# The stages of a convolution, FFN and attention kernel in another order, and the high and low parts of the values as one operand of 128 columns

### What is the reference?

```python
# layer 0: convolution module, then FFN
h = rms_norm(x, g_mix[0])
u = h @ w_pw1 + b_pw1                      # 1024 -> 2048
g = a * sigmoid(gate)                      # a, gate: the halves of u
c = depthwise_conv(g, width 31, causal) + b_dw
x = x + silu(layer_norm(c)) @ w_pw2 + b_pw2
h = rms_norm(x, g_ffn[0])
x = x + (silu(h @ w_gate) * (h @ w_up)) @ w_down      # 1024 -> 2816 -> 1024
# layer 1: attention in windows (16 heads, 4 key and value heads of 64), then FFN
q, k, v = split(rms_norm(x, g_mix[1]) @ w_qkv)        # q and k normed per head
s = q @ k.T * SCALE - slope * distance                # own chunk of 64 and the 2 before
p = exp(s - m) / (sum(exp(s - m)) + exp(sink - m))
x = x + (p @ v) @ w_o
x = x + ffn(rms_norm(x, g_ffn[1]))                    # as in layer 0
```

### What was edited?

The values' high and low parts lie side by side in one operand of 128 columns (`vt`). A product with it gives the high part's result on 64 partitions and the low part's on the other 64; ScalarE copies one half (`out_part`), VectorE adds the other (`out_sum`), and the high and low parts of the sum are then formed as before, from the sum. The low part now also meets the low part of the probabilities. Besides that, stages stand in another order. In a projection that is the first to meet new activations, all products with the high parts come first, then the low weights, then the low activations. The norm of A at the start runs between the products of the first projection, with parameters in two loads and dummy matmuls ahead (`keep_busy`). A's convolution alternates between two pairs of PSUM banks, with the joins of one tile inside the next, and gives 9 taps of 31 instead of 10 to ScalarE and GpSimd. Tables of ScalarE's functions are loaded ahead of the waits, and TensorE adds the last channel to the channel sum. The diff, cut to its core:

```diff
-NP = {"A": 10, "B": 10}
+NP = {"A": 9, "B": 10}
...
+def conv_order(h):
+
+
+    own = [[(p, q) for q in range(NQ[h])] for p in range(KD)]
+    if h == "B":
+        return sum(own, [])
+    out, ends = [], []
+    for p in range(KD):
+        out += own[p][:6] + ends + own[p][6:-2]
+        ends = own[p][-2:]
+    return out + ends
+
+
+CONV = {h: conv_order(h) for h in "AB"}
...
-        want = 0 if s < 2 else 1 if s in (5, 6) else 6 if s < 5 else 7
+        want = 0 if s < 2 else 2 if s in (5, 6) else 6 if s < 5 else 8
         new = KD * NQ["A"] if s == len(SEQ1) - 1 else done + want
-        new = min(new, glu * NQ["A"])
+        while any(p >= glu for p, _ in CONV["A"][done:new]):
+            new -= 1
...
+def products_a(s):
+
+    return 0 if s < 2 else min(KD * NP["A"], 2 * (s - 1) if s < 6 else 8 + 3 * (s - 5))
+
+
+def products_b(j):
+
+    return min(KD * NP["B"], NP["B"] * (j + 5) // NQ["B"]) if j else 0
...
-            vth = sb("vth", [P, 7, 2 * P], F32R, c)
-            vtl = sb("vtl", [P, 7, 2 * P], F32R, c)
+            vt = sb("vt", [P, 7, 4, P], F32R, c)
...
+        def v_part(w, rows, t0, t1, gp):
+
+            return vt[rows, t0:t1, 2 * gp:2 * gp + 2, HD * w:HD * (w + 1)]
...
+        RINGS = [(0, 4), (4, 4), (6, 2)]
...
+            def proj(h, key, ev, n, last=True, mid=None, ahead=None):
+
+                new = ev and waited.get(h, 0) < h_need(ev, KD - 1)
                 take(key, h)
                 out = parts(key)
-                pe.wait_ge(w_hi, n + 1)
+
+                def product(wt, src, k, start=False, stop=False):
+                    for o, c0, w in out:
+                        ins = nc.tensor.matmul(o, wt[n % 2][:, P * k:P * (k + 1)], src[h][:, k, c0:c0 + w],
+                                               start=start, stop=stop)
+                    return ins
+
                 for k in range(KD):
-                    if ev:
-                        wait_h(h, ev, k)
-                    for src in (hi_[h], lo_[h]):
-                        for o, c0, w in out:
-                            ins = nc.tensor.matmul(o, whi[n % 2][:, P * k:P * (k + 1)], src[:, k, c0:c0 + w],
-                                                   start=(k == 0 and src is hi_[h]), stop=False)
-                if last:
-                    ins.then_inc(whi_free, 1)
+                    if ahead is not None:
+                        ahead(k)
+                    if k == 0:
+                        pe.wait_ge(w_hi, n + 1)
+                    if new:
+                        pe.wait_ge(h_hi[h], h_need(ev, k))
+                    ins = product(whi, hi_, k, start=(k == 0))
+                    if not new:
+                        ins = product(whi, lo_, k)
+                if not new and last:
+                    whi_done(ins, n)
                 if mid is not None:
                     mid()
                 pe.wait_ge(w_lo, n + 1)
                 for k in range(KD):
-                    for o, c0, w in out:
-                        ins = nc.tensor.matmul(o, wlo[n % 2][:, P * k:P * (k + 1)], hi_[h][:, k, c0:c0 + w],
-                                               start=False, stop=(k == KD - 1))
+                    ins = product(wlo, hi_, k, stop=(not new and k == KD - 1))
+                if new:
+                    for k in range(KD):
+                        wait_h(h, ev, k)
+                        ins = product(whi, lo_, k, stop=(k == KD - 1))
                 ins.then_inc(pfull[place[key][0]], 1)
...
+            def keep_busy(n):
+
+                for _ in range(n):
+                    nc.tensor.matmul(ps[:, 7, 0:P], ident[:], ones_d[:], start=True, stop=True)
+
+            def half_a(k):
+
+                if k >= KD:
+                    return
                 b = take(("xn", k), "A", 1 - k % 2)
                 for t in range(4):
-                    pe.wait_ge(diag_ready, t + 1)
+                    pe.wait_ge(diag_a, t + 1)
                     ins = nc.tensor.matmul(ps[:, b, P * t:P * (t + 1)], stage[t][:, P * k:P * (k + 1)],
                                            diag[:, t, :], start=True, stop=True)
                 ins.then_inc(pfull[b], 1)
+
+            def other_params():
+                pe.wait_ge(params_in, 16 * 4)
+                b = take(("par", 1), "A", 1)
+                for z in range(2):
+                    ins = nc.tensor.transpose(ps[:, b, 248 + 120 * z:248 + 120 * (z + 1)],
+                                              R[0:120, P * (3 + z):P * (4 + z)], ident[0:120, 0:120])
+                for z in range(2):
+                    ins = nc.tensor.transpose(ps[:, b, 124 * z:124 * (z + 1)], R[0:124, P * (1 + z):P * (2 + z)],
+                                              ident[0:124, 0:124])
+                ins.then_inc(pfull[b], 1)
...
+            keep_busy(10)
...
+            keep_busy(14)
+            half_a(0)
+            half_a(1)
...
+                     ahead=(lambda k: half_a(k + 2)) if s == 0 else None)
+
+
+            b = take(("lm", "A"), "A")
+            pe.wait_ge(csummed, KD - 2)
+            nc.tensor.matmul(ps[:, b, :], ones_d[:], csum[:, 0:512], start=True, stop=False)
+            pe.wait_ge(c_ready, KD)
+            nc.tensor.matmul(ps[:, b, :], ones_d[:], gx["A"][:, ORDER["A"][-1], 0:512], start=False, stop=True
+                             ).then_inc(pfull[b], 1)
             proj("B", ("a", "B", 1), "mix0", load(("a", 1)))
             square_mean("lnA", lambda k: pe.wait_ge(sq_ready, k + 1))
+            keep_busy(24)
...
-                    pe.wait_ge(o_lo, u)
+                    pe.wait_ge(o_sum, u)
                 pe.wait_ge(pt_lo, u + 1)
+
                 if beta < 8:
                     for z, (r, slot) in enumerate(keys):
-                        for w, (v, p) in enumerate(((vth, pth), (vth, ptl), (vtl, pth))):
-                            ins = nc.tensor.matmul(ps[0:HD, 6, 0:256], v[:, slot, HD * g:HD * (g + 1)],
-                                                   p[:, 256 * z:256 * (z + 1)], start=(z == 0 and w == 0),
-                                                   stop=(z == len(keys) - 1 and w == 2))
+                        for w, p in enumerate((pth, ptl)):
+                            ins = nc.tensor.matmul(ps[:, 6, 0:256], vt[:, slot, g, :], p[:, 256 * z:256 * (z + 1)],
+                                                   start=(z == 0 and w == 0), stop=(z == len(keys) - 1 and w == 1))
...
-                        down(l, h, G - 1)
-                if (l, h) == (1, "A"):
-                    norm_mean("ffn1B")
+                        down(l, h, G - 1, (lambda: norm_mean("ffn1B")) if (l, h, G) == (1, "A", NG - 1) else None)
...
             def factor(ev):
                 i, h = EV.index(ev), ev[-1]
                 key = ("mean", ev)
+                nc.scalar.preload_act_table_set("natural_log_exp_and_others")
                 full(act, key)
...
+                if ev[:2] == "ln":
+                    nc.scalar.preload_act_table_set("silu_and_others")
...
             def row_factor(t0, t1):
+                nc.scalar.preload_act_table_set("natural_log_exp_and_others")
                 act.wait_ge(row_sq, t1)
-                nc.scalar.preload_act_table_set("natural_log_exp_and_others")
...
+                    for t in range(4, 9):
+                        w = P if t < 8 else TS
+                        nc.scalar.activation(diag[0:w, t, 0:w], ident[0:w, 0:w], ACT.Copy, scale=rsc[0:w, t:t + 1]
+                                             ).then_inc(diag_b, 1)
...
+            def out_part(h, beta, b):
+
+                if not 0 <= beta or b >= n_units(h, beta):
+                    return
+                u, g, _, _, _, _, _ = unit(h, beta, b)
+                act.wait_ge(pv_full, u + 1)
+                if u >= 2:
+                    act.wait_ge(o_lo, u - 1)
+                if beta < 8:
+                    nc.scalar.activation(nrm[u % 2][HD * (g % 2):HD * (g % 2 + 1), 0:256], ps[HD:P, 6, 0:256], ACT.Copy
+                                         ).then_inc(o_part, 1)
...
             def out_high(h, beta, b):
                 if not 0 <= beta or b >= n_units(h, beta):
                     return
                 u, g, ip, tl, _, _, _ = unit(h, beta, b)
-                act.wait_ge(pv_full, u + 1)
+                act.wait_ge(o_sum, u + 1)
                 if beta < 8:
                     r = slice(HD * (g % 2), HD * (g % 2 + 1))
                     i = 4 * (g // 2) + 2 * ip
                     nc.scalar.activation(hi_[h][r, i:i + 2, P * tl:P * (tl + 1)],
-                                         ps[0:HD, 6, 0:256].rearrange("p (s n) -> p s n", s=2), ACT.Copy
+                                         nrm[u % 2][r, 0:256].rearrange("p (s n) -> p s n", s=2), ACT.Copy
                                          ).then_inc(o_hi, 1)
...
                         if att:
+                            if b:
+                                out_high(att, prev, b - 1)
```

(184 more changed lines are left out.)

149 lines of the change are left out of this document (65 added, 84 removed).

### Where does the old version spend its time?

The page is one execution under the profiler, slowest core; times in us unless marked ns, Lnnn a source line. Parts: engine busy times, 40 slices in busy tenths (PEclk is TensorE's granted clock), DMA queues, the critical chain, the costliest instruction groups (busy, mean ns, idle before and its releaser), DMA issues.

```text
span 2285.2 us, 34556 instructions
## 1 busy us (share of the span) xinstructions
PE 2228.7 (98%) x13954; PEld 2017.0 (88%) x13954; DVE 1111.8 (49%) x1822; ACT 1037.8 (45%) x1659; POOL 1113.6 (49%) x573
## 2 busy tenths in 40 slices
PE   8998899999999999999999999999999999999999
PEld 7797678887889799999999898888888989999999
DVE  4987668873434544445443535454554142222223
ACT  6544655533524654544552466465655332222222
POOL 3787569975446533333334544333333443443433
PEclk9999899999999999999999999999999999999999
DMA  4111123332333522222222342222222323233222
GB/s 149 47 54 57 57 65 102 97 102 83 94 100 89 104 86 79 75 74 75 75 75 84 93 99 84 83 83 78 80 84 75 92 77 99 93 102 93 84 89 90
DMA packets 313644, 194.15 MB, mean 85 GB/s; under 512 B 40374, under 2 KB 286734, under 8 KB 313486
## 3 DMA queue, kind: packets, MB, share of 16 engines
q1 hardware_dynamic: 311608, 190.83, 28.3%
q10 hardware_dynamic: 1878, 1.11, 0.2%
HBM read 184.39 MB, written 5.10 MB: 83 GB/s over the span
## 4 chain that ended last, share of the span: by engine, by line
PE 91%; POOL 3%; DVE 2%; ACT 2%; issue 1%; DMA 0%; ACTq 0%; DVEq 0%; POOLq 0%
PE ps L346 42%; PE ps L355 21%; PE ps L560 14%; PE ps L567 7%; PE ps L530 2%; POOL accp L1940 2%; PE ps L516 1%; PE ps L364 1%; PE ps L492 1%; PE ps L491 1%; POOL wlo L1909 1%; PE ps L381 1%; DVE x L1592 1%; POOL rs L1919 0%; DVE sq L1401 0%
## 5 line engine op out<-in xcount | busy, mean ns | idle before, releaser
L1909 POOL TENSOR_TENSOR wlo<-raw,whi 128x1024 fp32r<-128x1024 f32 x342 | 838.9, 2453 | 1095.4 <-PE ps L355 763.7
L857 ACT ACTIVATE whi<-raw 128x1024 fp32r<-128x1024 f32 x342 | 361.8, 1058 | 628.4 <-PE ps L346 366.6
L346 PE MATMUL ps<-hBh,whi 128*128 128x272 f32 x2112 | 440.7, 290 | 6.0 <-DVE x L1592 3.2
L346 PE MATMUL ps<-hBl,whi 128*128 128x272 f32 x2112 | 440.0, 290 | 0.0
L346 PE MATMUL ps<-hAh,whi 128*128 128x512 f32 x1056 | 418.7, 397 | 18.5 <-DVE hAl L1406 10.5
L346 PE MATMUL ps<-hAl,whi 128*128 128x512 f32 x1056 | 416.1, 394 | 0.0
L1592 DVE TENSOR_TENSOR x<-ps,x 128x512 f32<-128x512 f32 (+1 forms) x368 | 258.4, 705 | 244.2 <-PE ps L567 181.3
L346 PEld LDWEIGHTS ps<-hBh,whi 128*128 128x128 f32 x2112 | 334.2, 190 | 8.9 <-issue 4.9
L346 PEld LDWEIGHTS ps<-hBl,whi 128*128 128x128 f32 x2112 | 332.4, 189 | 0.0
L355 PE MATMUL ps<-hBh,wlo 128*128 128x272 f32 x2112 | 291.2, 290 | 0.0
L355 PEld LDWEIGHTS ps<-hBh,wlo 128*128 128x128 f32 x2112 | 273.7, 188 | 2.5 <-issue 1.9
(11 more groups left out here) (254 smaller groups left out, 3161.7 us busy)
## 6 DMA issues: line engine op xcount, KB each, us to landing
raw<-in_w_gate_dram SPq DMA_DIRECT2D x88, 512.0 KB, 3.8
raw<-in_w_up_dram SPq DMA_DIRECT2D x88, 512.0 KB, 3.8
raw<-in_w_down_dram SPq DMA_DIRECT2D x88, 512.0 KB, 3.6
raw<-in_w_pw_dram SPq DMA_DIRECT2D x38, 512.0 KB, 4.0
raw<-in_w_qkv_dram SPq DMA_DIRECT2D x32, 256.0 KB, 3.7
raw<-in_w_o_dram SPq DMA_DIRECT2D x64, 128.0 KB, 2.9
stage<-in_x_prompt_dram SPq DMA_DIRECT2D x8, 512.0 KB, 5.7
raw<-in_w_qkv_dram SPq DMA_DIRECT2D x8, 512.0 KB, 3.7
```

The source lines that it names most:

```text
L346: ins = nc.tensor.matmul(o, whi[n % 2][:, P * k:P * (k + 1)], src[:, k, c0:c0 + w], start=(k == 0 and src is hi_[h]), stop=False)
L857: nc.scalar.activation(whi[n % 2][:], raw[n % 2][:], ACT.Copy).then_inc(w_hi, 1)
L1909: nc.gpsimd.tensor_tensor(wlo[n % 2][:], raw[n % 2][:], f(whi[n % 2][:]), ALU.subtract).then_inc(w_lo, 1)
```

### How fast was the old version?

| what | before |
|---|---|
| time, median of 3 runs | 2288.69 us (2288.39 to 2290.41) |
| the profiled execution's own time, and its span | 2286.99 us, 2285.2 us |
| TensorE matmul (PE) busy | 2228.7 us, 98% of the span, 13954 instructions |
| VectorE (DVE), ScalarE (ACT), GpSimd (POOL) busy | 1111.8, 1037.8, 1113.6 us |
| chain of waits that ended last, by engine | PE 91%, POOL 3%, DVE 2%, ACT 2%, issue 1% |
| VectorE's steps of A's convolution (L1508, 128x512) | 749 ns each |
| ScalarE's rounding of a weight tile (L857), GpSimd's low part of it (L1909) | 1058 ns, 2453 ns each |
| one projection of A in the chain: 16 products with the high weights, 8 with the low | 3.63 us, 1.81 us |

### What did the forecast say?

TensorE was taken to set the time, so gains were matmuls removed (about 11 us) and TensorE waits shortened (6, 5, 4, 5 and 3 us): 34 us in sum, giving 2255 us, between 2242 and 2270 us.

### Faster or slower?

The edit cost 2.5% of the run time.

The kernel takes 2347.34 us after the change (2345.83 to 2348.42), against 2288.89 us before, measured beside it: a ratio of 1.0254, with a 95% interval of 1.0236 to 1.0272. It is slower by 58 us. The forecast was 2255 us.

What follows compares the result with a forecast made beforehand.

Steps and rivals of the forecast that it cites:

- The step that failed: Whole kernel: TensorE, busy 98% of the span, sets the time; work moved between other engines counts only where TensorE waits.
- the added copy and sum: Attention values: both run while the next projection of some 5.5 us keeps TensorE busy.
- The way to slower that it named: Copy, sum, high part delay ScalarE's weight rounding; VectorE's extra steps lengthen the convolution; 2305 us; slower had chance 0.04.
- The 0.7 us per unit: Slower case: TensorE waits 0.7 us in each of 66 units because the longer chain holds up ScalarE's weight rounding.
- Its sum: Slower case's total: 0.7 us for each of 66 units, convolution 6 us longer, other gains gone: 2305 us.
- The products saved: Value products: 120 and the sample's 8 go, about 0.1 us each, 13 us; wider operand leaves about 11 us.
- The other stages: Waits shortened: layer norm, ffn0A and later norms 6 us, convolution 5, start 4, second half's first projection 5, norms' means/weights 3.
- The start: Kernel start, where TensorE stands half idle at half clock from 15 to 18 us: gives 4 us.
- a wait of 4.8 us: Wait placed before the second half's first projection; with its slow clock, removing it gives 5 us.

### Why was the prediction wrong?

The forecast was 2255 us, 34 us faster. The kernel took 2347.34 us, 58 us slower. The main cause is a line of ScalarE's order that the sum had no term for: at the end of each group of the two FFNs that run beside attention, ScalarE now rounds the next weight tile first, ahead of the copy of the last unit's result and of the exponentials. With that rounding put back behind the exponentials, and with it a second one that had moved ahead of the last exponentials, the changed kernel took 2265.14 us, so their place costs 82.2 us; moved in the kernel before, with nothing else changed, they cost 78.7 us.

How it costs so much: the rounding may overwrite its buffer only when the fourth of eight down projections has read it, some 5.5 us after their start. All that stands behind it in ScalarE's queue waits as long. VectorE needs two of those results, the half result for its sum and the exponentials for its reciprocals, ahead of its third addition to x; that addition frees the PSUM banks for the fifth down projection of half B. So TensorE, at the end of the fourth projection, starts a chain over ScalarE and VectorE that it must itself wait out. In half A, whose projections take one bank and not two, it reaches the seventh projection before it has to wait, and the waits are 1.7 to 2.3 us; in half B most are 4.5 to 5.4 us. In all they are 65.8 us in 20 places, against 6.3 us with the roundings put back. Most of the rest of the 82.2 us is a lower granted clock behind the waits: over the stretch of the two FFNs it was 0.97 on the mean, against 1.00 with the roundings put back, and the same products took 20 us longer. In one group of half B that was followed, 12 products after a wait of 5.2 us took 3.0 us instead of 1.5, at a granted clock of 0.54.

Point by point:

- The step that failed is the first: TensorE sets the time, so work moved between the other engines counts only where TensorE waits for them. The prediction took for this the places where TensorE waited before, and so put ScalarE's moved roundings at nothing. It didn't ask which instruction of ScalarE is itself released by TensorE and now stands ahead of something VectorE needs. The line was in the diff, and the waits that it made were hardly there before: those for additions to x grew from 3.9 us to 65.8 us.
- That the added copy and sum run while the next projection keeps TensorE busy holds for the first three units of a group. The fourth is followed by down projections, whose banks VectorE frees, and there the copy stood behind the rounding. With the copy alone moved ahead of the rounding the kernel took 2329.51 us, 17.8 us less; so this is a part of the cost and not its cause.
- The way to slower that it named, the longer chain of the values holding up the rounding, had the direction reversed: the rounding held up the chain. With the values in two operands again and the rounding left early, the kernel still took 2356.20 us. The 0.7 us per unit that it assumed did not appear: with the roundings put back the longer chain is at work, and the values in one operand still gain. Its sum does not come out either: 66 times 0.7 us and 6 us on 2288.69 us are 2341 us with the other gains gone, and not 2305. That this is near the measured time is luck.
- The products saved were sized well. Values in one operand are worth 12.5 us (2277.60 us without and 2265.14 us with them, both with the roundings put back); 11 us were forecast. A full unit's value products went from 0.69 us for six to 0.48 us for four in the chain of waits.
- The other stages were forecast to give 23 us and gave 11.8 us (2277.60 against 2289.40 us, with values and roundings as before). What follows in this item was read from the traces before and after, not tried. The start was to give 4 us, and a wait of 4.8 us, which the prediction put ahead of the second half's first projection, 5 us. That wait stood ahead of a projection of the first half, and it went down to 0.8 us; yet TensorE was done with the first half's projections there only 1.9 us earlier, at 81.18 us and not 83.12 us. Then it waited 4.5 us, ahead of the second half's first projection, where it had not waited before, and ran at a granted clock of 0.50 until 91 us. The wait ended just after a sigmoid of the first half (ScalarE, from PSUM) that started at 84.88 us where it had started at 79.68 us: the normalising of the second half took VectorE longer (two of its steps 4.20 us where two had taken 2.83 us), and more taps stood ahead of the sigmoid. The end of the convolution and the layer norm then more than made it up: the sigmoid that had started at 303.6 us started at 298.5 us, 5.1 us earlier after being 5.2 us late.

With the roundings put back the rest of the change took 2265.14 us, 24.3 us less than before and inside the forecast range of 2242 to 2270 us, though its largest term, the other stages, gave half of what was forecast. But the kernel as changed has the early rounding, and the forecast, which gave slower a chance of 0.04, had to find it.

### What carries over to other kernels?

An engine's queue is an order of waits as much as of work. Before an instruction is moved earlier, look up what releases it: one that waits for the busiest engine takes all that stands behind it along, and if any of that leads back to the busiest engine, by way of a buffer or a PSUM bank, that engine ends up waiting for itself. A free engine (ScalarE is busy 45% of the time here) is no excuse, and one such move can cost several times what the rest of a change gains: here 82.2 us against 24.3 us.

### What did the runs show of the hardware?

A copy of two columns became 1.6 us of the chain of waits. VectorE's copy of the sinks (128x2, within SBUF) takes 0.16 us where GpSimd is idle, but in one group of the kernel after it began while GpSimd was forming a low part, and both ended together, at 1008.19 and 1008.17 us. The timelines of VectorE and of GpSimd (start, us, engine, line, operation, and the idle time ahead with what ended it):

```profile
1006.53 1.66 DVE L1740 COPY sco<-nsink 128x2 f32<-128x2 f32 x1
```

```profile
1005.83 2.34 POOL L2041 TENSOR_TENSOR wlo<-raw,whi 128x1024 fp32r<-128x1024 f32 x1 [4.67 <-ACT whi L941]
```

It is so throughout the kernel after: of its 64 such copies, 59 began while GpSimd was forming a low part, took 1.2 to 2.3 us and ended 0.02 to 0.03 us after it, and the five others, of 0.16 us, met none. The early rounding is what starts GpSimd's subtraction there; in one such group with the roundings put back the same copy took 0.07 us of the chain, and GpSimd's next subtraction came after it. The Trainium skill's page "SBUF — State Buffer", section "Who interferes with whom", says that a copy by VectorE can need the pair of ports that it shares with GpSimd, and that the second to ask for them waits for the whole of the other's instruction. The trace agrees: the copy ended 0.02 us after the subtraction. So the reordering also put this collision on the path, in 12 groups, with 1.6 us of the chain in each. In the run with only the copy of the half result moved ahead of the rounding, the copy of the sinks is off the chain at the ends of the groups, and 54.5 us of waits remained; so it is not the main cost.
